# The second weight unit's low part in a norm: four VectorE pieces in place of one GpSimd operation

## The diff under test

In `norm_low` VectorE makes the low part of the second weight unit in the norms m = 0, 1 and 2, in four pieces of 128 x 512, one after each `hn_l` of blocks 2 to 5. The last piece announces the unit. GpSimd no longer makes that unit's low part in norms 1 and 2; its next work waits until all eight blocks of the norm are split and until the unit's low part is there. So its clearing of `acc` and `zero` in the first layer begins after the norm.

```diff
-                    n = FIRST + 2
-                    pool.wait_ge(wl_ready, 2)
-                if l:
-                    pool.wait_ge(hn_ready, KC * 2 * l + 3)
+                n = unit_no["in", l, 2]
+                pool.wait_ge(hn_ready, KC * (2 * l + 1))
+                pool.wait_ge(wl_ready, split_no[n])
                 upto(unit_no["in", l, 7] + 1)
...
                 if l == 0:
-                    pool.wait_ge(hn_ready, KC + 3)
-                    upto(unit_no["gate", l, 0] + 2)
+                    n = unit_no["up", 0, 0] + 1
+                    pool.wait_ge(hn_ready, KC * 2)
+                    pool.wait_ge(wl_ready, split_no[n])
                     full(pool, ("turn", 1, KC - 1))
                     nc.gpsimd.memset(acc[:, :, :], 0.0).then_inc(acc_zero, 1)
...
+            def low_piece(n, i):
+                s = n % RING
+                lo, hi = i * (UNIT // 4), (i + 1) * (UNIT // 4)
+                if i == 0:
+                    dve.wait_ge(wh_ready, split_no[n] + 1)
+                ins = v.tensor_tensor(wl[s][:, lo:hi], raw[s][:, lo:hi], wh[s][:, lo:hi].bitcast(F32), ALU.subtract)
+                if i == 3:
+                    ins.then_inc(wl_ready, 1)
...
             def norm_low(l, kind):
                 m = 2 * l + (kind == "pre_f")
+                following = {0: unit_no["in", 0, 1], 1: unit_no["up", 0, 0], 2: unit_no["in", 1, 1]}.get(m)
...
                     v.tensor_tensor(hn_l[:, c, :], nrm_v[:, c % 2, :], hn_h[:, c, :].bitcast(F32), ALU.subtract).then_inc(hn_ready, 1)
-                    if m == 0 and c == 3:
-                        low_unit(FIRST + 1)
+                    if following and 2 <= c < 6:
+                        low_piece(following, c - 2)
```

## The computation

```python
def run_layer(x, cond, l, P, rope, ctx_k, ctx_v):
    ...
    hn = rms_norm(x, P['g_attn_pre'][l]) * (1 + sc_a) + sh_a
    proj = hn @ P['w_in'][l]
    ...                                   # attention, Fourier mixing, output projection
    x = x + gt_a * rms_norm(mixed, P['g_attn_post'][l])

    hn = rms_norm(x, P['g_ffn_pre'][l]) * (1 + sc_f) + sh_f
    if l % 2 == 0:
        ff = swiglu(hn, P['w_gate'][i], P['w_up'][i], P['w_down'][i])
    else:
        ff = moe_ffn(hn, P['w_router'][i], P['e_gate'][i], P['e_up'][i], P['e_down'][i])
    x = x + gt_f * rms_norm(ff, P['g_ffn_post'][l])
    return x, k, v
```

## Where the time went without the edit

| what | value |
|---|---|
| median of three runs | 1785.11 us |
| profiled execution: its own time | 1789.19 us |
| its span | 1787.4 us |
| granted TensorE clock, mean | 0.948 |
| PE (TensorE matmul) busy | 1593.2 us, 89% |
| DVE (VectorE) busy | 758.0 us, 42% |
| ACT (ScalarE) busy | 648.0 us, 36% |
| POOL (GpSimd) busy | 468.0 us, 26% |
| POOL `wl<-raw,wh`, x57 | 4536 to 4652 ns each |
| DVE `hn_l<-nrm_v,hn_h`, x32: min / median / max | 811 / 816 / 3850 ns |
| DVE `nrm_v<-ps,mulc,modc` (context tokens), x32: median | 409 ns |

### Its profile

One profiled execution on the slowest core, in us unless ns is written; L12 is line 12 of the kernel. 1 busy time (PEld: TensorE's weight loads), 2 busy tenths in 40 slices (PEclk: granted clock), 3 DMA queues, 4 the chain that ended last, 5 costly groups with the idle time before them and its releaser, 6 DMA issues.

```text
span 1787.4 us, 23937 instructions
## 1 busy us (share of the span) xinstructions
PE 1593.2 (89%) x9555; PEld 1380.6 (77%) x9556; DVE 758.0 (42%) x1087; ACT 648.0 (36%) x877; POOL 468.0 (26%) x361
## 2 busy tenths in 40 slices
PE   6999999989999999999699988988579998998991
PEld 3997668879999999998598866867467886786781
DVE  2206665151222222222612566343757544754742
ACT  4321444351111112212522245334356444644631
POOL 0330235363333333333442035420511010010003
PEclk9999999989999999999899999986789999899996
DMA  9321674214221222222031254202769665876814
GB/s 360 120 71 36 217 256 142 71 73 152 70 71 70 70 70 70 70 70 70 24 131 52 71 176 144 98 21 107 262 233 326 216 220 184 283 235 188 303 49 143
DMA packets 41990, 250.20 MB, mean 140 GB/s; under 512 B 4992, under 2 KB 7168, under 8 KB 15904
## 3 DMA queue, kind: packets, MB, share of 16 engines
q1 hardware_dynamic: 34912, 224.57, 35.6%
q0 software_dynamic: 6256, 21.56, 4.4%
q10 hardware_dynamic: 720, 2.62, 0.4%
HBM read 229.33 MB, written 19.46 MB: 139 GB/s over the span
## 4 chain that ended last, share of the span: by engine, by line
PE 76%; DVE 10%; ACT 3%; issue 3%; DMA 3%; POOL 3%; SPq 0%; POOLq 0%; DVEq 0%; ACTq 0%
PE ps L407 27%; PE ps L813 13%; PE ps L716 8%; PE ps L831 6%; PE ps L683 5%; PE ps L512 3%; DVE wl L1914 3%; PE ps L545 2%; DVE smn L1642 2%; PE ps L556 2%; PE ps L420 1%; DVE probs L1658 1%; DMA raw<-stream 1%; PE ps L632 1%; POOL rstd L1087 1%
## 5 line engine op out<-in xcount | busy, mean ns | idle before, releaser
L1060 POOL TENSOR_TENSOR wl<-raw,wh 128x2048 fp32r<-128x2048 f32 x57 | 263.4, 4630 | 493.1 <-ACT wh L1248 474.6
L813 PE MATMUL ps<-wh,xg 128*128 128x512 f32 x768 | 256.4, 406 | 22.3 <-issue 18.2
L407 PE MATMUL ps<-hn_h,wh 128*128 128x320 f32 x1088 | 252.3, 313 | 14.0 <-ACTq L1449 8.4
L407 PE MATMUL ps<-hn_l,wh 128*128 128x320 f32 x1088 | 249.2, 310 | 0.0
L407 PE MATMUL ps<-hn_h,wl 128*128 128x320 f32 x1088 | 248.8, 310 | 0.0
L407 PEld LDWEIGHTS ps<-hn_h,wh 128*128 128x128 f32 x1088 | 182.5, 189 | 19.4 <-ACTq L1449 11.0
L813 PEld LDWEIGHTS ps<-wh,xg 128*128 128x128 f32 x768 | 150.0, 195 | 56.7 <-issue 25.0
L407 PEld LDWEIGHTS ps<-hn_l,wh 128*128 128x128 f32 x1088 | 183.2, 189 | 0.0
L407 PEld LDWEIGHTS ps<-hn_h,wl 128*128 128x128 f32 x1088 | 183.0, 189 | 0.0
L813 PE MATMUL ps<-wl,xg 128*128 128x512 f32 x384 | 154.3, 402 | 0.0
L1914 DVE TENSOR_TENSOR wl<-raw_x,wh 128x2048 fp32r<-128x2048 f32 x48 | 109.7, 2292 | 77.2 <-ACT wh L1466 75.4
(11 more groups left out here) (267 smaller groups left out, 2916.6 us busy)
## 6 DMA issues: line engine op xcount, KB each, us to landing
raw<-stream SPq DMA_DIRECT2D x155, 1024.0 KB, 4.9
raw_x<-stream SPq DMA_DIRECT2D x48, 1024.0 KB, 5.1
sum_d<-zero POOLq DMA_DIRECT2D x7, 512.0 KB, 5.8
x<-x SPq DMA_DIRECT2D x5, 512.0 KB, 10.2
hn_d<-hrow ACTq DMA_DIRECT2D x5, 512.0 KB, 2.6
eacc<-sum_d SPq DMA_DIRECT2D x5, 512.0 KB, 5.5
y<-x SPq DMA_DIRECT2D x5, 512.0 KB, 2.6
hn_d<-zero POOLq DMA_DIRECT2D x2, 512.0 KB, 9.7
```

What stands on the lines that cost most here:

```text
L407: last = mm(o, w_of(hi[sl], k), xp[:, k, xc[0]:xc[1]], start=(k == 0 and hi is wh and xp is hn_h), stop=(k == KC - 1 and hi is wl))
L813: last = mm(bank(b + st, 0, 512), xg[h][:, kk, part, st * 128:(st + 1) * 128], w[:, k * 512:(k + 1) * 512], start=(kk == 0 and i == 0), st ...
L1060: nc.gpsimd.tensor_tensor(wl[s][:, :], raw[s][:, :], wh[s][:, :].bitcast(F32), ALU.subtract).then_inc(wl_ready, 1)
```

## Expected

The prediction took TensorE to set the pace where the change acts. From 1785.1 us it subtracted 4.4 for the second and third norm and 0.1 for the first, giving 1780.6; it predicted 1780.8 us, range 1779.0 to 1783.2.

## Timing with the edit

New time over old: 0.9952, so close to no change.

The changed kernel took 1778.50 us in the median of 11 runs (1772.72 to 1779.59); the kernel before, now with 11 runs as well, 1785.11 us (1778.00 to 1793.75). The recorded ratio is 0.9952, with a 95% interval of 0.9935 to 0.9969: 8.6 us faster, 5.5 to 11.6. The profiled execution took 1776.15 us, with a span of 1774.4 us.

What follows compares the result with a forecast made beforehand.

Steps and rivals of the forecast that it cites:

- GpSimd shuts VectorE out: Second and third norm: VectorE's low part takes 3.85 us instead of 0.82 while GpSimd works on its operands; TensorE idles 1.96 us.
- The step falls from 4.51 to 2.30 us: Second and third norm: with GpSimd out, the held-up channel-block step falls to 2.30 us, 2 x 2.21 = 4.4 us less.
- The forecast of 4.4 us for both norms: Second and third norm: 2 x 2.21 = 4.4 us less, all on the path that sets the end.
- A piece of 0.6 us fits into VectorE's waiting: Norm blocks: with a piece of about 0.6 us, VectorE works 1.85 us of a 2.30 us step, within time it now waits.
- 0.1 us for the first norm: First norm: the whole low part already on VectorE is merely cut up, for a gain of 0.1 us.
- GpSimd's later clearing costs nothing: After the norm: clearing the accumulator starts later; the next unit's low part, done at 404.7, is wanted at about 412: no cost.
- The way to a slower end: Three norms: queued pieces delay each of four blocks about 1.2 us, 14 us against 4.4 won, about 1795 us; slower: chance 0.04.
- the sum 1785.1 - 4.4 - 0.1: Whole kernel: the time before, less 4.4 us for two norms and 0.1 us for the first, gives 1780.6 us.
- The range: Whole kernel: 1779.0 to 1783.2 us around a predicted 1780.8; the times before spread over 2.3 us.

## Looking back

### Why the prediction was right in its mechanism and too small in its sum

**Main cause.** In the kernel before, VectorE's low part of a channel block (two inputs in SBUF) is held until GpSimd is through with its own two-input low part of a weight unit: 3.85 us in place of 0.82, with TensorE idle for 1.96 us, once in the second and once in the third norm. The change takes both holds away, 4.0 us by the norms' lengths in the traces (17.88 to 15.84 us, 17.79 to 15.82). The rest is TensorE's clock: three untouched stages behind these norms (the feed-forward of layer 0, called the dense part, the mixing of layer 1, and the routing ahead of the experts) spent less time at 1.2 GHz, the lower of its two levels, and were 5.6 us shorter in the traces. The measured gain is 8.6 us (interval 5.5 to 11.6).

**GpSimd shuts VectorE out: right.** The prediction took VectorE's long operation as shut out while GpSimd works. With GpSimd's operation made twice in a row, the block's low part `hn_l` was held twice in a norm, and both times ended 0.67 to 0.68 us behind GpSimd's end; the kernel took 1792.91 us against 1784.72. The Trainium skill, "SBUF — State Buffer", section "SBUF: two separate sides", says that the read and write port pair that the two engines share is locked for a whole instruction, for a VectorE operation with two SBUF inputs only against a GpSimd one that reads SBUF. The traces agree on both sides: GpSimd's clearing of `acc`, which reads nothing, ran over an `hn_l` in the kernel before and didn't hold it:

```profile
389.37 4.40 POOL L1193 MEMSET acc<- 128x5120 f32 x1 [5.68 <-PE ps L447]
...
389.68 0.81 DVE L1618 TENSOR_TENSOR hn_l<-nrm_v,hn_h 128x640 fp32r<-128x640 f32 x1
```

**The step falls from 4.51 to 2.30 us: right.** A step goes from one channel block's product to the next block's; steps of 2.30 and 2.31 us were measured. The forecast of 4.4 us for both norms was 0.4 too high by their lengths (2.04 and 1.97 us less). The norms begin at the lower clock, and that part was a little longer after the change: in the second norm 3.9 to 4.0 us before, 4.6 and 4.1 us after. With the change left out of the second norm, the third spent the same 3.7 us at the lower clock as in the kernel before, and there it was 2.23 us shorter (17.79 to 15.56), which is the forecast.

**A piece of 0.6 us fits into VectorE's waiting: right, the size a little off.** It takes 0.69 us, and 0.56 us of waiting are left in the block. (The 1.85 us put for VectorE's work in a block should add up to 1.83, which changes nothing.) The cutting itself isn't needed: with one whole operation of 2.29 us on VectorE behind block 3 that step was 2.43 us, and the kernel took 1774.02 us, while that with the four pieces, timed beside it, took 1774.73.

**0.1 us for the first norm: seen in its step, not in its length.** The step beside VectorE's whole operation took 2.43 us (51.79 to 54.22); with the pieces it takes 2.31 (52.31 to 54.62). The norm's length, 15.2 to 16.7 us before and 15.6 and 16.5 after, can't show it.

**GpSimd's later clearing costs nothing: right.** In the second norm it began at 390.29 us, after the norm. The next weight unit's low part was done at 405.6 us in place of 404.7, and TensorE waited for neither.

**The way to a slower end**, in which each piece delays a block by 1.2 us, didn't come up: no product waited behind a piece.

**The failed step: the sum 1785.1 - 4.4 - 0.1.** It took every stage outside the norms as unchanged, so it put a change in TensorE's clock there at nothing, and gave no reason for it. Three of these stages weren't unchanged, and were 5.6 us shorter together: the dense part 472.8 to 471.2 us, the mixing of layer 1 307.3 to 305.4 and 303.8, the routing 43.6 to 41.6 and 42.8. Their difference is TensorE's clock. In the last products of the dense part the same idle time of 2.53 us was followed by a stretch of matmuls 0.42 to 0.43 us apart, at a granted clock of 0.50, in all three executions of the kernel before, and by none in the two of the change; in the mixing the same matmuls kept TensorE busy 285.8 us before and 283.2 or 281.6 after, at a mean granted clock of 0.97 against 0.98 and 0.99. The timed executions agree: the mean granted clock was 0.947 over 57 of the kernel before and 0.952 over 17 of the change. That the norms ahead set this off is seen in one execution of a kernel in which only the second norm kept its hold: up to the third norm its stages from the second norm on were as long as in the kernel before, and from there it was 3.3 us shorter in the mixing and 1.1 in the routing. The Trainium skill, "TensorE: Matmul & The Clock Gate", Part 1, tells of two rates, 1.2 and 2.4 GHz; the spacings of 0.43 and 0.23 us are about a factor of two apart, which agrees.

The range was narrow for the same reason. It leaned on three executions that spread over 2.3 us; 57 of them spread over 14 (1777.27 to 1791.30), and the experts alone took 462.3, 449.4 and 449.8 us in three executions of one kernel, with 48, 27 and 27 us of them at the lower clock.

**What stays open.** The norms and these stages add up to 9.7 us, within the interval. But with the hold kept in the second norm alone the trace adds up to 6.7 us less, and the timed runs to 3.0 (1.1 to 5.0), which the one hold that is gone (2.2) would nearly explain. So how the 4 to 5 us beyond the waiting divide among stages in the mean isn't shown, and how much of them is in the experts can't be said from one or two traces for each variant. Nor is it shown that another change of the same length would gain the same. With one whole operation on VectorE the total gain was the same, but the dense part won nothing (472.9 us). With one hold in each of three norms, a block later, the dense part won the same 1.5 us, and the second norm lost 1.8 to the clock; with these holds at their old place the mixing was 1.6 us longer than before. What decides where a slow stretch falls is open.

### What to carry to other kernels

Look for a two-input VectorE operation that is several times its median while GpSimd works on SBUF operands: the excess is the rest of GpSimd's operation, and if TensorE's next block hangs on it, giving GpSimd's work to VectorE's idle time wins the whole wait, in pieces or in one. Price such a wait by TensorE's idle time, but widen the range by some us where short idle gaps follow later: moving the program by 2 us can add or take away stretches at the lower clock in stages that the change never touches. To tell the two apart, compare unchanged stages over several executions of the same kernel, with their matmul counts, busy time and granted clock.

### What the runs showed of the hardware that was not expected

- The clock's pattern against the program repeats: three executions of one kernel, whose totals differ by 10 us, took 307.24, 307.28 and 307.28 us for the same stage. The differences between executions were in the experts (449 to 462 us), in the first norm (15.2 to 16.7 us) and in the stretch from it to the second (314.7 to 316.2 us).
- Idle gaps of nearly one length had opposite outcomes, depending on where they lay: 1.95 to 2.04 us behind the third block of a norm were followed by the full rate (pairs of 0.46 us) 15 times of 15; 2.02 to 2.04 us behind the fourth, by a slow stretch 3 times of 3 (the norm then 19.7 in place of 17.8 us); 2.52 to 2.60 us at the second hold of a norm, 5 times of 5; and 2.53 us at the end of the dense part, by a slow stretch at once in all three executions of the kernel before, 1.3 us later with one whole operation on VectorE, and not at all in the two of the change.
- When GpSimd's operation was made twice in a row, VectorE's held operation got its turn between the two, in both norms; GpSimd's second one then took 5.02 and 5.03 us in place of 4.57.
